# A streaming encoder step: Strassen's scheme moved from the down products of the FFN to its up products

## The chip, the cores and the metric

The program runs on one core of a Trainium2 chip. Five engines of the core matter here: TensorE (PE in the rows, with its weight loads as PEld), VectorE (DVE), ScalarE (ACT), GpSimd (POOL), and SyncE (SP), which issues the loads. The metric is the device time of one execution in microseconds (us), the median of several.

## The reference

Two layers of an encoder for 512 prompt frames and 64 sample frames that share every weight; all data are 32-bit floats. The change concerns only the FFN, which each layer computes twice:

```python
D_MODEL = 1024
...
D_FF = 2816
...
def rmsnorm(x, g):
    xf = x.astype(jnp.float32)
    y = xf * lax.rsqrt(jnp.mean(xf * xf, axis=-1, keepdims=True) + NORM_EPS)
    return (y * g.astype(jnp.float32)).astype(x.dtype)

def swiglu(u, w_up, w_down):
    gate, val = jnp.split(u @ w_up, 2, axis=-1)
    return (jax.nn.silu(gate) * val) @ w_down
...
    h = x + 0.5 * swiglu(rmsnorm(x, w['ffn1_norm']), w['ffn1_up'], w['ffn1_down'])
```

Between the two FFNs stand the attention and recurrence heads and an output projection, behind the second one a gated embedding.

## The kernel before

**Tiling.** Everything is kept transposed: 128 features on the partitions, the 576 tokens in the free dimension, in two halves of 288 (HALF). The state `h` is 8 such tiles (KD). A product's 128 output features for 288 tokens fill one PSUM bank, and the 8 banks are dealt out in pairs.

**Precision.** Each 32-bit operand is split into a rounded part and a rest, and a product is three matmuls: hi times hi, hi times lo, lo times hi. For weights ScalarE writes `w_hi` (a Copy that rounds) and VectorE `w_lo` (raw minus `w_hi`); for the input ScalarE writes `xg_hi` (h times gain) and VectorE `xg_lo`. A weight chunk is 1024 wide. There are 4 slots for split chunks, and `step(n)` on either engine splits the chunk three ahead of the one that TensorE uses (AHEAD). Raw chunks come from SyncE's queue into `w_raw`.

**The FFN.** D_FF is 22 pairs: a gate tile and a value tile of 128 features each, in groups of 8, 8 and 6 (FF_GROUPS). For each group the up products of all its pairs are computed (`dense`, 96 matmuls a pair), then the down products of these hidden features, 8 output tiles, added to `h` with the factor one half. The norm's inverse root `r` is applied to the up products when VectorE reads them from PSUM (`scaled`). ScalarE's silu and VectorE's product of gate and value follow, then the split of that hidden tile.

**Strassen's scheme** (the Winograd form: 7 block products in place of 8) is used in the down products of the two groups of 8. A pair of output tiles times two halves of the hidden features is a 2 x 2 block matrix A11 to A22; the hidden features by token halves are B11 to B22. GpSimd forms the weight sums S1 to S4 (`combine_weights`) and the hidden sums T1 to T4 (`combine_hidden`). `down_pair` computes P1 to P7, 84 matmuls for a pair of tiles, and `add_product` adds each into the output quarters it belongs to, 14 additions of 128 x 288. The group of 6 uses plain down products.

**What sets the order.** Each engine runs its own hand-written sequence, and semaphores tie them together: `made` (TensorE finished a tile), `drained` (VectorE has read it, so the banks are free), `whi_ready` and `wlo_ready` (a split chunk), `s_done` (a weight sum). An instruction that waits holds up everything behind it on its engine. At each FFN's start the input tiles are split one by one as the tiles before them (`out0` to `out7`, or `gate0` to `gate7`) enter `h`; GpSimd sums their squares for the norm (`squares`).

## Time and profile before

| | us |
|---|---|
| median of 3 executions | 2404.86 (2403.54 to 2408.2) |
| the profiled execution | 2412.24 |
| its span, first to last instruction | 2410.5 |
| TensorE busy | 2358.1 (98%) |
| VectorE busy | 1479.1 (61%) |
| ScalarE busy | 850.8 (35%) |
| GpSimd busy | 600.6 (25%) |

The mean granted TensorE clock of the span is 0.997 of full speed. A row of a timeline gives the start in us from the span's start, the time from the first start to the last end of the instructions merged in it, engine, line, operation, output and inputs, and their number; what stands in brackets is the idle time of the engine before it and what ended it. Matmuls overlap, so their recorded durations are longer than their spacing. VectorE's and ScalarE's rows overlap too: the next instruction can start some 0.09 us before the recorded end of the one before.

### The profile page before, as it was taken

To read this page: it belongs to the slowest core of one execution; us is meant where nothing else is said; L and a number is where in the kernel's file an instruction comes from. 1 tells how busy PE (TensorE), PEld (TensorE's weight loads), DVE (VectorE), ACT (ScalarE), POOL (GpSimd) and SP (SyncE) were. 2 spreads that over 40 slices of the span, in tenths; PEclk is the share of its full clock that TensorE was granted. 3 is DMA by queue.
4 is the path that set the end of the run, shared out by engine and by line. 5 is a ranking of instruction groups with operands and counts; after the bars stand their busy time and mean duration, and the time that the engine had idled before them with its cause. 6 is when DMAs were issued, how large, how long until landed. Compare 5 with 4: busy or idle time off the path is not lost. (4 is left out here: it accounts for less than half of the span.)

```text
span 2410.5 us, 44172 instructions
## 1 busy us (share of the span) xinstructions
PE 2358.1 (98%) x18814; PEld 2287.3 (95%) x18814; DVE 1479.1 (61%) x1998; ACT 850.8 (35%) x1259; POOL 600.6 (25%) x450
## 2 busy tenths in 40 slices
PE   8999999999999999999999999999989999999997
PEld 8999999987799999999999999999967999999997
DVE  6574755787545574845656658457865457657466
ACT  4332323435533332323333323234366233223231
POOL 0331503101131422404305123040021415023043
PEclk9999999999999999999999999999999999999999
...
GB/s 158 70 100 84 79 121 96 80 62 50 1 62 79 79 97 96 71 100 102 81 79 70 106 87 86 102 105 71 63 32 1 86 75 77 97 78 107 87 88 66
DMA packets 60306, 194.53 MB, mean 81 GB/s; under 512 B 9137, under 2 KB 13489, under 8 KB 60153
## 3 DMA queue, kind: packets, MB, share of 16 engines
...
## 5 line engine op out<-in xcount | busy, mean ns | idle before, releaser
L1730 PE MATMUL ps<-xg_hi,w_hi 128*128 128x288 f32 x3616 | 779.1, 297 | 12.7 <-DVE w_lo L1013 11.0
L1730 PE MATMUL ps<-xg_hi,w_lo 128*128 128x288 f32 x3616 | 774.3, 296 | 0.0
L1730 PE MATMUL ps<-xg_lo,w_hi 128*128 128x288 f32 x3616 | 774.1, 296 | 0.0
L1730 PEld LDWEIGHTS ps<-xg_hi,w_hi 128*128 128x128 f32 x3616 | 582.8, 189 | 16.7 <-DVE w_lo L1013 11.0
L1730 PEld LDWEIGHTS ps<-xg_lo,w_hi 128*128 128x128 f32 x3616 | 583.2, 189 | 0.0
L1730 PEld LDWEIGHTS ps<-xg_hi,w_lo 128*128 128x128 f32 x3616 | 582.9, 189 | 0.0
L1013 DVE TENSOR_TENSOR w_lo<-w_raw,w_hi 128x1024 fp32r<-128x1024 f32 x280 | 356.7, 1275 | 199.8 <-ACT w_hi L703 199.5
L703 ACT ACTIVATE w_hi<-w_raw 128x1024 fp32r<-128x1024 f32 x280 | 292.9, 1047 | 148.9 <-PE ps L1730 67.4
L1752 PE MATMUL ps<-ops_hi,w_hi 128*128 128x288 f32 x896 | 264.8, 296 | 0.0
L1752 PE MATMUL ps<-ops_lo,w_hi 128*128 128x288 f32 x896 | 264.4, 295 | 0.0
L1752 PE MATMUL ps<-ops_hi,w_lo 128*128 128x288 f32 x896 | 263.4, 294 | 0.0
L1647 POOL TENSOR_TENSOR raw_s<-raw_s 128x512 f32<-128x512 f32 x128 | 192.0, 1513 | 90.5 <-DVE w_lo L1018 43.3
L1018 DVE TENSOR_TENSOR w_lo<-raw_s,w_hi 128x1024 fp32r<-128x1024 f32 (+1 forms) x128 | 172.9, 1351 | 40.0 <-ACT w_hi L706 40.0
L1104 DVE SCALAR_TENSOR_TENSOR h<-ps,h 128x288 f32<-128x288 f32 (+3 forms) x224 | 168.4, 752 | 9.5 <-DVE h L1104 0.5
L706 ACT ACTIVATE w_hi<-raw_s 128x1024 fp32r<-128x1024 f32 (+1 forms) x128 | 119.0, 948 | 153.7 <-POOL raw_s L1647 104.2
L1752 PEld LDWEIGHTS ps<-ops_hi,w_hi 128*128 128x128 f32 x896 | 168.7, 188 | 2.2 <-DVE w_lo L1018 1.3
L1752 PEld LDWEIGHTS ps<-ops_hi,w_lo 128*128 128x128 f32 x896 | 168.4, 188 | 0.0
L1752 PEld LDWEIGHTS ps<-ops_lo,w_hi 128*128 128x128 f32 x896 | 168.2, 188 | 0.0
L1654 POOL TENSOR_TENSOR ops_raw<-keep 128x288 f32<-128x288 f32 x32 | 25.8, 807 | 460.5 <-DVE keep L1149 460.5
L1730 PE MATMUL ps<-hid_hi,w_hi 128*128 128x288 f32 x640 | 137.3, 296 | 0.0
L1730 PE MATMUL ps<-hid_hi,w_lo 128*128 128x288 f32 x640 | 137.0, 296 | 0.0
L1730 PE MATMUL ps<-hid_lo,w_hi 128*128 128x288 f32 x640 | 137.0, 296 | 0.0
...
## 6 DMA issues: line engine op xcount, KB each, us to landing
...
```

The lines of the kernel that those rows point to most:

```text
L703: act.activation(w_hi[:, s, :], raw_home(name), ACT.Copy).then_inc(whi_ready.sem, 1)
L706: act.activation(item_slot(w_hi, n, count), item_raw(q, i), ACT.Copy).then_inc(whi_ready.sem, 1)
L1013: dve.tensor_tensor(w_lo[:, s, :], raw_home(ITEM[n]), w_hi[:, s, :].bitcast(F32), ALU.subtract).then_inc(wlo_ready.sem, 1)
L1018: dve.tensor_tensor(item_slot(w_lo, n, count), item_raw(q, i), item_slot(w_hi, n, count).bitcast(F32), ALU.subtract).then_inc(wlo_ready.se ...
L1104: ins = dve.scalar_tensor_tensor(to, src, 0.5, to, ALU.mult, ALU.add)
L1647: pool.tensor_tensor(W(to), W(x), W(y), op).then_inc(s_done.sem, 1)
L1654: pool.tensor_tensor(ops_raw[:, T1, k, :], keep[:, k, HALF:TOK], keep[:, k, 0:HALF], ALU.subtract).then_inc(t_done.sem, 1)
L1730: ins = pe.matmul(ps[:, bank(u) + c, 0:HALF], w, m[:, k, c * HALF:(c + 1) * HALF], start=(k == kts[0] and i == 0), stop=(k == kts[-1] and ...
L1752: ins = pe.matmul(ps[:, product_bank(v0, i), 0:HALF], w, x[:, op, k, :], start=(k == 0 and e == 0), stop=(k == 3 and e == 2))
```

## The change

The seven-product scheme moves. All 22 up pairs of each FFN are computed by it, and all down products are plain. A pair's block matrix now has gate and value tile as its rows and the two halves of the 1024 input features as its columns. The block operands of the input (`x_hi`, `x_lo`: B11, T1, B21, B22, T3, T2, T4) are built once per FFN, tile by tile as `h` is completed: from the first four tiles B11 and T1, from each of the last four with its partner the other five (`operand_hi` on ScalarE, `operand_sums` and `operand_lo` on VectorE). The weight sums on GpSimd (`combine`) are made for every up pair.

The seven products of a pair go through 6 banks in rotation. ScalarE copies P1 to SBUF (`p1`); VectorE adds the others in a chain (`add`): u2 = P1 + P6, gate = P1 + P2 and u2 + P5 + P3, u3 = u2 + P7, value = u3 + P4 and u3 + P5. It scales gate and value by the inverse root, which now stands in PSUM (`r_psum`, the two other banks; the `reciprocal` writes it there in the first pair of the FFN), and multiplies silu(gate) with value. ScalarE writes `hid_hi`; `hid_lo`, VectorE's before, is GpSimd's. Order on the queues: VectorE ends pair t-1 (`rest`) inside pair t, and ScalarE's `hidden(t - 1)` stands ahead of the first weight split of pair t+1. TensorE's loops over pairs are written out. The first pair of an FFN uses another order of the products. Some loads move: the gains (`par`) go after the operands, `p_raw` and the mixer's inputs behind the last up pair.

```diff
-PARTS = 6
-PAIR_ITEMS = 4
-PRODUCTS = (("P1", 0, "A11", B11, (0, 1, 2, 3)), ("P5", 0, "S1", T1, (1, 3)), ("P2", 1, "A12", B21, (0,)),
-            ("P3", 1, "S4", B22, (1,)), ("P6", 2, "S2", T2, (1, 2, 3)), ("P4", 2, "A22", T4, (2,)),
-            ("P7", 3, "S3", T3, (2, 3)))
...
+ITEM_PARTS = (("A11", "A12"), ("S2", "S1"), ("S4", "S3"), ("A22",))
+PAIR_ITEMS = len(ITEM_PARTS)
+PRODUCT = dict(P1=(0, "A11", B11), P2=(0, "A12", B21), P6=(1, "S2", T2), P5=(1, "S1", T1), P3=(2, "S4", B22),
+               P7=(2, "S3", T3), P4=(3, "A22", T4))
+FIRST_ORDER = ("P1", "P5", "P2", "P3", "P6", "P7", "P4")
+ORDER = ("P1", "P2", "P6", "P5", "P3", "P7", "P4")
+SUMS = dict(P2=1, P6=2, P3=4, P7=5, P5=6, P4=7)
+FFN_BANKS = 6
...
+                both = slice(B21, B22 + 1)
+                act.activation(x_raw[:, both, k, :], halves(h[:, t, :]), ACT.Copy, scale=scale).then_inc(x_scaled.sem, 1)
+                act.activation(to.x_hi[:, both, k, :], halves(h[:, t, :]), ACT.Copy, scale=scale).then_inc(xop_hi.sem, 1)
+                act.wait_ge(x_half.sem, x_half.at(L, operands(f) + 4 + 3 * (t - 3)))
+                act.activation(to.x_hi[:, T3:T4 + 1, k, :], x_raw[:, T3:T4 + 1, k, :], ACT.Copy).then_inc(xop_hi.sem, 1)
...
+                    def hidden(t):
+
+                        p = hid_before(f, g) + t
+                        act.wait_ge(prod_done.sem, prod_done.at(L, p + 1))
+                        act.activation(halves(m.hid_hi[:, t, :]), m.c[p % 2][:, 2:4, :], ACT.Copy) \
+                           .then_inc(hidhi_ready.sem, 1)
...
+                        p, n = hid_before(f, g) + t, CH[f"{f}.{g}.pair{t}.0"]
                         step(L, n)
...
+                        if t:
+                            gated(t - 1)
+                        act.wait_ge(up_made.sem, up_made.at(L, OPS * p + 1))
+                        if p:
+                            act.wait_ge(c_step.sem, c_step.at(L, OPS * (p - 1) + 2))
+                        act.activation(p1[:, :], ps[:, OPS * t % FFN_BANKS, 0:HALF], ACT.Copy).then_inc(p1_done.sem, 1)
+                        if t:
+                            hidden(t - 1)
+                        step(L, n + 1)
+                        step(L, n + 2)
...
+                scale = par[:, gain + k:gain + k + 1]
+                dve.wait_ge(x_scaled.sem, x_scaled.at(L, operands(f) // 4 + t - 3))
+                dve.scalar_tensor_tensor(x_raw[:, T3, k, :], h[:, k, HALF:TOK], scale, x_raw[:, B22, k, :],
+                                         ALU.mult, ALU.subtract).then_inc(x_half.sem, 1)
+                dve.wait_ge(x_half.sem, done + 1)
+                dve.scalar_tensor_tensor(x_raw[:, T2, k, :], h[:, k, 0:HALF], scale, x_raw[:, T3, k, :],
+                                         ALU.mult, ALU.subtract).then_inc(x_half.sem, 1)
+                dve.wait_ge(x_half.sem, done + 2)
+                dve.tensor_tensor(x_raw[:, T4, k, :], x_raw[:, B21, k, :], x_raw[:, T2, k, :], ALU.subtract) \
+                   .then_inc(x_half.sem, 1)
+
...
+                dve.wait_ge(x_half.sem, x_half.at(L, operands(f) + 4 + 3 * (t - 3)))
+                for i, ops in enumerate((slice(B21, B22 + 1), slice(T3, T4 + 1))):
+                    dve.wait_ge(xop_hi.sem, done + i + 1)
+                    dve.tensor_tensor(x_lo[:, ops, k, :], x_raw[:, ops, k, :], to.x_hi[:, ops, k, :].bitcast(F32),
+                                      ALU.subtract).then_inc(xop_ready.sem, 1)
...
+                    def add(t, name, out, other, no):
+
+                        p, order = hid_before(f, g) + t, order_of(f, g, t)
+                        j = order.index(name)
+                        dve.wait_ge(up_made.sem, up_made.at(L, OPS * p + j + 1))
+                        dve.tensor_tensor(out, ps[:, (OPS * t + j) % FFN_BANKS, 0:HALF], other, ALU.add) \
+                           .then_inc(c_step.sem, 1)
+
+                    def summed(t, no):
+                        dve.wait_ge(c_step.sem, c_step.at(L, OPS * (hid_before(f, g) + t) + no))
...
+                    def rest(t):
+
+                        p = hid_before(f, g) + t
+                        c = m.c[p % 2]
+                        summed(t, 5)
+                        add(t, "P4", c[:, 2, :], u3[:, :], 7)
+                        summed(t, 7)
+                        dve.tensor_tensor(c[:, 2:4, :], c[:, 2:4, :], r_psum, ALU.mult).then_inc(v_ready.sem, 1)
+                        dve.wait_ge(v_ready.sem, v_ready.at(L, p + 1))
+                        dve.wait_ge(silu_done.sem, silu_done.at(L, p + 1))
+                        dve.tensor_tensor(c[:, 2:4, :], c[:, 0:2, :], c[:, 2:4, :], ALU.mult).then_inc(prod_done.sem, 1)
...
+                        if t:
+                            rest(t - 1)
+                        dve.wait_ge(p1_done.sem, p1_done.at(L, p + 1))
+                        if p >= 2:
+                            dve.wait_ge(hid_ready.sem, hid_ready.at(L, p - 1))
+                        add(t, "P2", c[:, 0, :], p1[:, :], 1)
+                        step(L, n + 1)
+                        add(t, "P6", u2[:, :], p1[:, :], 2)
+                        summed(t, 2)
+                        add(t, "P5", c[:, 1, :], u2[:, :], 3)
+                        step(L, n + 2)
+                        summed(t, 3)
+                        add(t, "P3", c[:, 1, :], c[:, 1, :], 4)
+                        if g == 0 and t == 0:
+                            add(t, "P7", u3[:, :], u2[:, :], 5)
+                            summed(t, 5)
+                            add(t, "P5", c[:, 3, :], u3[:, :], 6)
+                            dve.wait_ge(root_done.sem, root_done.at(L, 1 if f == "ffn1" else 5))
+                            dve.reciprocal(r_psum, halves(r[:, :])).then_inc(drained.sem, 1)
+                            dve.wait_ge(drained.sem, drained.at(L, US[f"{f}.norm"] + 1))
+                        summed(t, 4)
+                        dve.tensor_tensor(c[:, 0:2, :], c[:, 0:2, :], r_psum, ALU.mult).then_inc(g_ready.sem, 1)
+                        if not (g == 0 and t == 0):
+                            add(t, "P7", u3[:, :], u2[:, :], 5)
+                            summed(t, 5)
+                            add(t, "P5", c[:, 3, :], u3[:, :], 6)
+                        step(L, n + 3)
+                    rest(pairs - 1)
...
+            def hidden_lo(L, f, g, t):
+
+                p = hid_before(f, g) + t
+                pool.wait_ge(hidhi_ready.sem, hidhi_ready.at(L, p + 1))
+                pool.tensor_tensor(halves(m.hid_lo[:, t, :]), m.c[p % 2][:, 2:4, :],
+                                   halves(m.hid_hi[:, t, :].bitcast(F32)), ALU.subtract).then_inc(hid_ready.sem, 1)
...
+                for g, pairs in enumerate(FF_GROUPS):
+                    for t in range(pairs):
+                        if t + 1 < pairs:
+                            combine(L, f, g, t + 1, (0, 1))
+                        if t:
+                            hidden_lo(L, f, g, t - 1)
+                        if t + 1 < pairs:
+                            combine(L, f, g, t + 1, (2, 3))
+                    hidden_lo(L, f, g, pairs - 1)
+                    if g + 1 < len(FF_GROUPS):
+                        combine(L, f, g + 1, 0, range(4))
...
+            def bank_wait(L, f, g, t, i):
+
+                if i >= FFN_BANKS:
+                    t, j = divmod(i - FFN_BANKS, OPS)
+                    p, name = hid_before(f, g) + t, order_of(f, g, t)[j]
+                    if name == "P1":
+                        pe.wait_ge(p1_done.sem, p1_done.at(L, p + 1))
+                    pe.wait_ge(c_step.sem, c_step.at(L, OPS * p + SUMS.get(name, 2)))
+                elif g:
...
+            def up_pair(L, f, g, t):
+
+                p, n = hid_before(f, g) + t, CH[f"{f}.{g}.pair{t}.0"]
+                first = g == 0 and t == 0
+                for j, name in enumerate(order_of(f, g, t)):
+                    item, weight, op = PRODUCT[name]
+                    i, s = OPS * t + j, (n + item) % W_SLOTS
+                    pe.wait_ge(wlo_ready.sem, wlo_ready.at(L, n + item + 1))
+                    bank_wait(L, f, g, t, i)
+                    off = item_place(t, item, weight) * (CHUNK_W // 2)
+                    ready_at = operands(f) + (1 if op == B11 else 2 if op == T1 else 9 if op in (B21, B22) else 10)
+                    for k in range(KD // 2):
+                        if first:
+                            pe.wait_ge(xop_ready.sem, xop_ready.at(L, ready_at + 2 * k))
+                        wh, wl = (w[:, s, off + P * k:off + P * k + P] for w in (w_hi, w_lo))
+                        for e, (w, x) in enumerate(((wh, m.x_hi), (wh, x_lo), (wl, m.x_hi))):
+                            ins = pe.matmul(ps[:, i % FFN_BANKS, 0:HALF], w, x[:, op, k, :],
+                                            start=(k == 0 and e == 0), stop=(k == KD // 2 - 1 and e == 2))
+                    ins.then_inc(up_made.sem, 1)
+                    if first and j == 4:
+                        norm(L, f"{f}.norm", L * 32 + (8 if f == "ffn1" else 24))
+
```

The three engines below serve an up pair in the steady state of a first group. VectorE, one pair before: the gate tile scaled, the last hidden rests of the pair before, a weight rest, the value tile scaled, the product, its hidden rests, a weight rest.

```order
L1041 TENSOR_TENSOR gates_108<-ps,r 128x576
L1124 TENSOR_TENSOR ops_lo<-ops_raw,ops_hi_107 128x288
L1013 TENSOR_TENSOR w_lo<-w_raw,w_hi 128x1024
L1041 TENSOR_TENSOR p_raw<-ps,r 128x576
L1149 TENSOR_TENSOR p_raw<-gates_108,p_raw 128x576
L1160 TENSOR_TENSOR ops_lo<-p_raw,ops_hi_107 128x2x288
L1013 TENSOR_TENSOR w_lo<-w_raw,w_hi 128x1024
```

After, from one product of gate and value on (`c_even`, `c_odd` hold gate and value of even and odd pairs, `u_81` is u2, `u_82` u3, `p_80` is p1); the P4 sum, the scaling of value and the next product follow:

```order
L1177 TENSOR_TENSOR c_even_110<-c_even_110 128x576
L1161 TENSOR_TENSOR c_odd<-ps,p_80 128x288
L1047 TENSOR_TENSOR w_lo<-raw_s_75,w_hi 128x1024
L1161 TENSOR_TENSOR u_81<-ps,p_80 128x288
L1161 TENSOR_TENSOR c_odd<-ps,u_81 128x288
L1047 TENSOR_TENSOR w_lo<-raw_s_75,w_hi 128x1024
L1161 TENSOR_TENSOR c_odd<-ps,c_odd 128x288
L1204 TENSOR_TENSOR c_odd<-c_odd,ps 128x576
L1161 TENSOR_TENSOR u_82<-ps,u_81 128x288
L1161 TENSOR_TENSOR c_odd<-ps,u_82 128x288
L1047 TENSOR_TENSOR w_lo<-raw_s_75,w_hi 128x1024
L1047 TENSOR_TENSOR w_lo<-raw_s_75,w_hi 128x512
```

The weight rests per pair go from two to four (one half-wide), and seven sums from PSUM stand between them.

ScalarE, one pair before (weight splits, the split of hidden blocks, silu):

```order
L703 ACTIVATE w_hi<-w_raw 128x1024
L773 ACTIVATE ops_hi_107<-p_raw 128x2x288
L703 ACTIVATE w_hi<-w_raw 128x1024
L750 ACTIVATE ops_hi_107<-ops_raw 128x3x288
L763 ACTIVATE gates_108<-gates_108 128x576
```

After, from the three weight splits of one pair to the next's:

```order
L725 ACTIVATE w_hi<-raw_s_76 128x1024 x3
L725 ACTIVATE w_hi<-raw_s_76 128x512
L781 ACTIVATE c_even_110<-c_even_110 128x576
L798 ACTIVATE p_80<-ps 128x288
L787 ACTIVATE hid_hi_107<-c_even_110 128x576
L725 ACTIVATE w_hi<-raw_s_75 128x1024 x3
```

The split of the hidden tile (`hid_hi`) now stands directly ahead of three weight splits, and a copy of P1 is new.

GpSimd before, at the end of an up stage of 8 and into the down stage: weight sums, and the sums of hidden blocks.

```order
L1647 TENSOR_TENSOR raw_s_75<-raw_s_75 128x512 x4
L1659 TENSOR_TENSOR ops_raw<-keep,p_raw 128x288
L1661 TENSOR_TENSOR ops_raw<-keep,ops_raw 128x288
L1663 TENSOR_TENSOR ops_raw<-p_raw,ops_raw 128x288
L1659 TENSOR_TENSOR ops_raw<-keep,p_raw 128x288
```

After, two up pairs: two weight sums of the pair after next or of the next (`raw_s_75` and `raw_s_76` alternate), and the rest of the hidden tile between them.

```order
L1687 TENSOR_TENSOR raw_s_76<-raw_s_76 128x512 x2
L1693 TENSOR_TENSOR hid_lo_108<-c_odd,hid_hi_107 128x576
L1687 TENSOR_TENSOR raw_s_76<-raw_s_76 128x512 x2
L1687 TENSOR_TENSOR raw_s_75<-raw_s_75 128x512 x2
L1693 TENSOR_TENSOR hid_lo_108<-c_even_110,hid_hi_107 128x576
L1687 TENSOR_TENSOR raw_s_75<-raw_s_75 128x512 x2
```

Four weight sums and one 576-wide subtraction fall to GpSimd in every up pair, where the up stage had only the hidden sums before.

## Rows read from the trace of the kernel before

**Rows 1.** The page, part 1: busy us (share of span) xinstructions, all engines.

```profile
PE 2358.1 (98%) x18814; PEld 2287.3 (95%) x18814; DVE 1479.1 (61%) x1998; ACT 850.8 (35%) x1259; POOL 600.6 (25%) x450
```

**Rows 2.** Chain of waits, second layer's second FFN: start, us, engine and line.

```profile
1930.99 89.59 PE ps L1730 x672
...
2065.32 102.61 PE ps L1730 x768
2167.93 44.75 PE ps L1752 x336
2212.68 128.32 PE ps L1730 x960
```

**Rows 3.** Windows by stage: us; busy of PE, PEld, DVE, ACT, POOL; clock, DMA.

```profile
2065.30:2167.90 102.60, 102.60 (x770) 102.60 (x770) 49.88 (x55) 29.88 (x39) 20.32 (x17) 1.00 0.26 87
2167.90:2212.60 44.70, 44.70 (x337) 44.27 (x335) 40.89 (x45) 15.37 (x17) 21.05 (x15) 1.00 0.24 83
```

**Rows 4.** Timeline of VectorE, two Strassen down stages: start, us, operation, count.

```profile
2058.24 0.68 DVE L1018 TENSOR_TENSOR w_lo<-raw_s,w_hi 128x512 fp32r<-128x512 f32 x1
...
2179.74 2.33 DVE L1018 TENSOR_TENSOR w_lo<-raw_s,w_hi 128x1024 fp32r<-128x1024 f32 x1 [1.49 <-ACT w_hi L706]
...
2183.52 1.22 DVE L1018 TENSOR_TENSOR w_lo<-raw_s,w_hi 128x1024 fp32r<-128x1024 f32 x1
2184.65 0.75 DVE L1104 SCALAR_TENSOR_TENSOR h<-ps,h 128x576 f32<-128x576 f32 x1
2185.32 1.33 DVE L1018 TENSOR_TENSOR w_lo<-raw_s,w_hi 128x512 fp32r<-128x512 f32 x1
2186.57 2.21 DVE L1104 SCALAR_TENSOR_TENSOR h<-ps,h 128x1152 f32<-128x1152 f32 x2
2188.69 1.46 DVE L1018 TENSOR_TENSOR w_lo<-raw_s,w_hi 128x1024 fp32r<-128x1024 f32 x1
2190.08 1.01 DVE L1104 SCALAR_TENSOR_TENSOR h<-ps,h 128x288 f32<-128x288 f32 x2
...
2193.66 1.22 DVE L1018 TENSOR_TENSOR w_lo<-raw_s,w_hi 128x1024 fp32r<-128x1024 f32 x1
```

**Rows 5.** Timeline of GpSimd, the later of these stages.

```profile
2179.68 1.31 POOL L1647 TENSOR_TENSOR raw_s<-raw_s 128x512 f32<-128x512 f32 x1
2184.81 4.26 POOL L1647 TENSOR_TENSOR raw_s<-raw_s 128x512 f32<-128x512 f32 x3 [3.82 <-DVE w_lo L1018]
```

**Rows 6.** Timeline of VectorE, a plain up stage, one value tile.

```profile
2129.57 0.76 DVE L1041 TENSOR_TENSOR p_raw<-ps,r 128x576 f32<-128x576 f32 x1 [2.72 <-PE ps L1730]
2130.36 0.76 DVE L1149 TENSOR_TENSOR p_raw<-gates,p_raw 128x576 f32<-128x576 f32 x1
2131.88 0.76 DVE L1160 TENSOR_TENSOR ops_lo<-p_raw,ops_hi 128x576 fp32r<-128x576 f32 x1 [0.75 <-ACT ops_hi L773]
```

**Rows 7.** Timeline of ScalarE at the same tile.

```profile
2131.16 0.69 ACT L773 ACTIVATE ops_hi<-p_raw 128x576 fp32r<-128x576 f32 x1 [5.56 <-DVE p_raw L1149]
2131.75 1.04 ACT L703 ACTIVATE w_hi<-w_raw 128x1024 fp32r<-128x1024 f32 x1
```

**Rows 8.** Timeline of VectorE, a plain down stage, last group.

```profile
2306.69 1.22 DVE L1013 TENSOR_TENSOR w_lo<-w_raw,w_hi 128x1024 fp32r<-128x1024 f32 x1 [1.07 <-ACT w_hi L703]
...
2328.81 2.43 DVE L1045 SCALAR_TENSOR_TENSOR xg_lo<-h,par,xg_hi 128x576 fp32r<-128x576 f32 x2
```

**Rows 9.** Timeline of GpSimd at the same places.

```profile
2306.71 2.49 POOL L1608 TENSOR_TENSOR acc<-acc,sq 128x576 f32<-128x576 f32 x1
...
2328.98 1.66 POOL L1606 TENSOR_TENSOR sq<-h 128x576 f32<-128x576 f32 x1 [0.57 <-DVE h L1189]
```

**Rows 10.** Timeline of VectorE: the program's start; a later inverse root.

```profile
10.85 5.19 DVE L1045 SCALAR_TENSOR_TENSOR xg_lo<-h,par,xg_hi 128x576 fp32r<-128x576 f32 x7
...
1931.80 3.75 DVE L1035 RECIPROCAL r<-r 128x576 f32<-128x576 f32 x1 [5.76 <-ACT r L716]
```

**Rows 11.** Timeline of ScalarE, the program's start.

```profile
16.81 4.70 ACT L732 ACTIVATE sq<-h 128x576 f32<-128x576 f32 x8
```

645 lines of the change are left out of this document (268 added, 377 removed).

## The prediction

> **What bounds the kernel now.** The page's busy times come first [rows 1]: TensorE is busy 98% of the span, and its 18,814 matmuls are what the span is made of. The chain of waits says the same of one FFN [rows 2]: one unbroken run of TensorE, 768 matmuls of a plain up stage in 102.61 us and 336 of a Strassen down stage in 44.75 us, so 0.133 us a matmul in both. The windows by stage then show who could take over [rows 3]: in an up stage VectorE works 49.9 of 102.6 us, in a Strassen down stage 40.9 of 44.7. There it is nearly full, and TensorE still does not wait. The timelines of VectorE and GpSimd [rows 4 to 9] give the price of each operation and show what happens when the two work at once. All of the prediction hangs on those.
>
> **TensorE's own work.** A plain up pair is 96 matmuls (2 tiles x 8 k x 3 x 2), 12.8 us; seven products are 7 x 4 x 3 = 84, 11.2 us. For 22 pairs that is 35.2 us less per FFN. Two down stages go from 336 to 384 matmuls, +6.4 us each. Net 168 matmuls or 22.4 us per FFN, 90 us in four. That is the gain if nothing else is late. The other four banked products per pair need much more of VectorE, so I laid one pair out row by row.
>
> **VectorE's work for a pair after the change.** Prices, start to start of the next: w_lo of 1024 wide 1.13 (2183.52 to 2184.65), of 512 wide 0.60 (0.68 alone), a scaling by a PSUM operand 576 wide 0.67 (0.75 recorded), a sum 288 wide 0.36, or 0.55 where it needs the sum just before (two in 1.01) [rows 4]; a 576-wide operation that needs the one before starts 0.79 after it [rows 6]. So 3 x 1.13 + 0.60 for the weights, seven sums with two dependent ones 2.9, two scalings and the product with their waits 2.4: 9.3 us. It would fit into 11.2.
>
> **Two things stretch it.** First, ScalarE's order. Behind the product of gate and value (say it ends at 0) stands hid_hi, and only behind that the w_hi of the next pair's first item; ScalarE starts 0.04 after its releaser, and the two take 0.59 and 1.04 [rows 6, 7]. So w_hi is there at 1.68. VectorE has one sum to do meanwhile, until 0.36, then waits 1.3 us. Second, VectorE and GpSimd hold each other up when both read two SBUF operands. A w_lo that begins at 2179.74 under GpSimd's 1.31 us sum takes 2.33 us, 1.08 after that sum ends; one of 512 wide takes 1.33 in place of 0.68; sums with a PSUM operand run through unhurt (0.75, with GpSimd busy) [rows 4, 5]. It works the other way too: GpSimd's 576-wide sum lasts 2.49, 1.29 after the w_lo ends, and between two VectorE operations in a row GpSimd gets its turn: 2.43 for two of 0.81, with its own 1.66 between [rows 8, 9]. The change keeps four weight sums per pair there (1.2 each when blocked) and adds hid_lo (priced as that 1.29 to 1.42).
>
> Laid end to end, from a product's end at 0, TensorE ahead: hid_lo 0.8 to 2.2 on GpSimd; first w_lo wants to start at 1.7, ends at 3.3; P6 and P5 sums to 4.2; GpSimd's third weight sum 3.3 to 4.5, second w_lo 4.5 to 5.6; P3, gate scaling, P7, P5 to 7.7; GpSimd's fourth sum 5.6 to 6.7, which the next w_hi needs (6.8 to 7.8); GpSimd's next pair's first sum 6.8 to 8.1; third w_lo 8.1 to 9.2; GpSimd's second sum 9.2 to 10.4; fourth w_lo to 10.9; P4, scaling, product to **12.9 us**. Of this 2.4 us are waits for GpSimd (0.5, 0.35, 0.25, 1.25) and 1.6 for ScalarE. TensorE is not in the loop: it needs 11.2, and its waits for banks (P4 for the P6 sum, P6 for the last P5 sum) fall inside. So a pair takes 12.9, as long as the plain pair of 12.8, and the 35 us are gone.
>
> **A group and an FFN.** From TensorE's first product of a group, the first gate-value product ends at 15.2 (P4 at 11.2, then the fourth w_lo, a sum, a scaling, the product, each late behind GpSimd). In a group of 8 five full turns follow (64.7), then 11.7 and 10.6 without GpSimd's sums; hid_hi and hid_lo 2.2, the last k of the first down tile 0.8, seven down tiles of 6.4: 150.1 us against 147.4 [rows 2], +2.7. A group of 6: 15.2 + 38.8 + 11.7 + 10.6 + 2.2 + 0.8 + 33.6 = 112.9 against 115.2 (864 matmuls), -2.3. In the first group the inverse root, 3.75 us [rows 10], now stands between the sums of pair 0 with nothing to hide it: TensorE's norm stands behind the fifth product, ScalarE's root is there at 11.2, VectorE's inverse at 15.3, and only then follow the gate scaling, the third and fourth w_lo, and rest of the pair. The first product ends at 19.8 in place of 15.2, and the group costs +6.5. Sum +6.9 per FFN, **+28 us** in four.
>
> **The starts of the FFNs.** Operands were xg_hi and xg_lo, one VectorE operation of 0.81 a tile. Now an out tile of the second half costs VectorE the sum into h (to 0.8 after TensorE), a w_lo (1.9), three chained half-width combinations with GpSimd's square and its sum between them (3.3, 4.9, 5.5), the rests of B21 and B22 (6.2) and, behind ScalarE's copy, of the other three blocks (7.6). That is more than TensorE's 6.4, and the weight sums of pair 0 fall between the fifth and the sixth tile and push that tile to 10.3. Tile by tile the lag grows: B21 of the last tile is ready 12.4 us after the last out tile. P2 needs it for its last k, while P1, P5 and three k of P2 cover 4.4: 8 us of wait, twice. Behind the gate tiles (sigmoid, product and sum more) I get 10 us, once. At the start of the program the operands run on ScalarE and VectorE in turn, about 3.3 us for each of four tiles, and the squares (4.70) and their sums come after: a first product 19 us later than now, when the rests took 5.19 for seven tiles [rows 10, 11]. Together **+45 us**. Bounds: none of it if all hid under P1, P5 and the norm (0), twice as much if each step also waits for GpSimd (90); I take the worked value.
>
> Costed at nothing: the loads of p_raw and the mixer's operands now wait on SyncE for the last up pair, and the loads of down6 and down7 queue behind them; VectorE first splits down6 three tiles of 4.8 later, and that cover is gone only if they take over 14 us. The load of par stands ahead of up8 and waits for the operands; up8 is wanted four pairs later. TensorE's loops are written out now; the looped stage and the written-out Strassen stage both show 0.133. Gone with the old scheme are the hidden blocks' combinations on GpSimd and the product-by-product sums into h; the down stages then ask 1.13 + 0.67 of VectorE in 6.4 us and bound nothing.
>
> **The sum.** Profiled execution 2412.24 (span 2410.5) + 28 + 45 = 2485; it lies 7.4 above the median of 2404.86, so **2478 us** for the median, +3%.
>
> **What the Trainium skill says.** Its page Perfetto Trace Analysis, section Optimizing Scalar/DVE Operations, warns that moving operations between VectorE and GpSimd might not help because they share an SBUF read port; that speaks against hid_lo's move, and rows 4, 5, 8 and 9 agree. By it the sum is the forecast; if the engines were independent here, the second rival below.
>
> **Rivals.**
> *A shorter turn.* The worst wait, 1.25, arises where the third and fourth w_lo follow each other and GpSimd slips in between. If GpSimd's second sum came later, the turn is 11.7: 52 full turns x 1.2 = 62 us less, 2416. For it: that sum depends on the first and is issued only 0.1 before. Against it: rows 8 and 9, where GpSimd slipped in.
> *TensorE stays the bound, and it is faster.* If the port costs nothing the same layout gives 10.9, under 11.2. It decides at a turn of 11.2. Then -90 and the starts +45 remain: 2360. For it: in the Strassen down stage VectorE's turn is 10.1 us (2183.52 to 2193.66) with the same four sums, and TensorE never waits [rows 3, 4]. Against it: there no w_hi waited behind a VectorE product, and GpSimd had no hid_lo.
> *Worse starts.* Waits of 8 us and more could let TensorE's clock fall, and operand tiles could each lose another turn to GpSimd: +35, 2513.
>
> **Chances.** Forecast 0.57 (its own range 2445 to 2503), shorter turn 0.14 (2403 to 2440), TensorE-bound 0.19 (2340 to 2400), worse 0.10 (2503 and up). The range 2360 to 2503 leaves out half of the second rival and the last, 0.2. A measurement of this kernel can tell about 0.2% (4.8 us) from no change: faster 0.19 (the second rival), same 0.05 (the lower end of the first), slower 0.76.
>
> **What the new profile would show.** Right: up pairs 12.7 to 13.1 us apart, TensorE idle 1.7 a pair with VectorE (w_lo or a sum) as releaser, w_lo means of 1.7 or more, VectorE waiting over 1 us for w_hi behind each product; stalls of about 8 us in each FFN's second product. Wrong: up pairs 11.2 apart and TensorE still at 98%; then the port or ScalarE's order was misjudged. If pairs match but the total does not, the starts were mis-sized.

## The result, and the profile after

The changed kernel takes **2523.24 us** (median of 4, 2520.46 to 2523.7) against 2404.2 of the kernel before timed beside it: ratio 1.0489, 95% interval 1.0471 to 1.0508. It is slower, as forecast (2478), but by 119 us where 73 were forecast, and 20 us beyond the upper end of the range (2503). The profiled run has a span of 2521.6 us, 111.1 more than before; the mean granted clock is 0.982 (0.997 before). The steps below are compared span with span.

The page, part 1 (answers [rows 1]; busy us, share of the span, instructions):

```profile
PE 2306.0 (91%) x18142; PEld 2216.2 (88%) x18142; DVE 1791.4 (71%) x2510; ACT 957.1 (38%) x1443; POOL 1016.0 (40%) x634
```

TensorE has 672 instructions fewer, as counted, and 52 us less to do, but it now waits: 91% busy. Of the 90 us that its fewer matmuls are worth, a part already went into matmuls that ran at half speed (the paragraph on the clock below). VectorE gained 312 us of busy time, GpSimd 415.

What TensorE waited for in the FFNs (waits of the engine; us in total, times, longest):

```profile
PE ps L1827 <- DVE u L1161: 77.0, 66, 2.0
PE ps L1827 <- DVE x_lo L1109: 42.7, 9, 8.5
PE ps L1775 <- POOL hid_lo L1693: 25.9, 12, 3.4
PE ps L1827 <- DVE w_lo L1047: 13.4, 1, 13.4
```

The first row is the wait for the P6 sum (`u`), about 1.5 us in each full pair and 0.4 in a pair at a group's end. The second is the operands at the starts of the FFNs. The third is the last hidden tile of each of the 12 groups: 3.1 to 3.4 us in the four groups of 6, 1.5 to 1.7 in the eight groups of 8. The fourth is the program's first weights (10.99 before).

Stages of the last FFN, by windows (columns as in [rows 3]): its start and first pair, and the up stage of the second group:

```profile
2007.40:2038.60 31.20, 21.99 (x150) 21.31 (x149) 30.20 (x30) 14.04 (x18) 15.69 (x10) 0.84 0.13 40
...
2173.60:2270.50 96.90, 90.30 (x672) 88.83 (x671) 80.33 (x106) 38.75 (x53) 56.91 (x31) 1.00 0.24 81
```

VectorE works 80 of 97 us in an up stage where it had 50 of 103, TensorE 90 of 97. GpSimd works 57 where it had 20. In the start VectorE is busy for 30.2 of 31.2 us, and the clock is 0.84.

**One turn.** VectorE's timeline over a full pair, from product to product (answers [rows 4, 6]; start, us, operation; `c_odd` and `c_even` hold gate and value, `u` u2 or u3, `p` P1):

```profile
2201.00 0.76 DVE L1177 TENSOR_TENSOR c_odd<-c_odd 128x576 f32<-128x576 f32 x1
...
2203.46 1.62 DVE L1047 TENSOR_TENSOR w_lo<-raw_s,w_hi 128x1024 fp32r<-128x1024 f32 x1 [1.33 <-ACT w_hi L725]
2205.00 0.45 DVE L1161 TENSOR_TENSOR u<-ps,p 128x288 f32<-128x288 f32 x1
...
2205.86 1.45 DVE L1047 TENSOR_TENSOR w_lo<-raw_s,w_hi 128x1024 fp32r<-128x1024 f32 x1
...
2209.72 2.92 DVE L1047 TENSOR_TENSOR w_lo<-raw_s,w_hi 128x1024 fp32r<-128x1024 f32 x2 [0.40 <-ACT w_hi L725]
...
2213.84 0.76 DVE L1177 TENSOR_TENSOR c_even<-c_even 128x576 f32<-128x576 f32 x1
```

GpSimd in the same turn (answers [rows 5]), `hid_lo` and then four sums, two of them of the pair after:

```profile
2202.55 1.44 POOL L1693 TENSOR_TENSOR hid_lo<-c_odd,hid_hi 128x576 fp32r<-128x576 f32 x1 [3.30 <-ACT hid_hi L787]
2203.96 8.14 POOL L1687 TENSOR_TENSOR raw_s<-raw_s 128x512 f32<-128x512 f32 x4
```

ScalarE in the same turn (answers [rows 7]):

```profile
2201.79 0.69 ACT L787 ACTIVATE hid_hi<-c_odd 128x576 fp32r<-128x576 f32 x1 [3.56 <-DVE c_odd L1177]
...
2208.63 1.58 ACT L725 ACTIVATE w_hi<-raw_s 128x1024 fp32r<-128x1024 f32 x2 [4.25 <-POOL raw_s L1687]
```

From product to product, 2201.00 to 2213.84, it is 12.84 us. Step by step as the prediction laid it out: ScalarE is at 2201.79 with hid_hi and only then at w_hi, so VectorE idles 1.33 us (the brackets of the second row). The first w_lo takes 1.62 where 1.13 is its price, held up by hid_lo, the second 1.45, held up by a weight sum, the third and fourth together 2.92 where 1.73 is their price; ahead of the third VectorE waits 0.40 for a w_hi whose engine had been idle for 4.25 until that pair's fourth sum was there. The sums from PSUM take 0.45 whatever GpSimd does (0.44 to 0.46 for all 616 of them).

**Groups.** From the chain of waits, TensorE's first product of the second and of the third group (start, us, engine and line):

```profile
2173.60 6.36 PE ps L1827 x48
...
2324.04 6.36 PE ps L1827 x48
```

A group of 8 takes 150.44 us (2173.60 to 2324.04). The last group goes from there to 2439.2, 115.2.

**The last FFN's start.** VectorE, from the next-to-last operand tile on (`h` is the sum of the out tile, L1087 to L1093 are the three chained combinations, `x_lo` the rests of the operand blocks):

```profile
2006.17 0.74 DVE L1574 TENSOR_TENSOR h<-ps,h 128x576 f32<-128x576 f32 x1
...
2011.00 0.46 DVE L1093 TENSOR_TENSOR x_raw<-x_raw 128x288 f32<-128x288 f32 x1
...
2013.43 0.75 DVE L1574 TENSOR_TENSOR h<-ps,h 128x576 f32<-128x576 f32 x1
...
2015.22 1.40 DVE L1087 SCALAR_TENSOR_TENSOR x_raw<-h,par,x_raw 128x288 f32<-128x288 f32 x1
2016.66 1.53 DVE L1090 SCALAR_TENSOR_TENSOR x_raw<-h,par,x_raw 128x288 f32<-128x288 f32 x1
2018.23 1.40 DVE L1093 TENSOR_TENSOR x_raw<-x_raw 128x288 f32<-128x288 f32 x1
2019.67 3.75 DVE L1109 TENSOR_TENSOR x_lo<-x_raw,x_hi 128x576 fp32r<-128x576 f32 x2
```

GpSimd beside the last of these tiles (square and sum for the norm, then the weight sums of the FFN's second pair):

```profile
2014.26 2.06 POOL L1647 TENSOR_TENSOR sq<-h 128x576 f32<-128x576 f32 x1 [3.60 <-DVE h L1574]
2016.39 1.49 POOL L1649 TENSOR_TENSOR acc<-acc,sq 128x576 f32<-128x576 f32 x1
2017.85 2.91 POOL L1687 TENSOR_TENSOR raw_s<-raw_s 128x512 f32<-128x512 f32 x2
2020.93 3.64 POOL L1687 TENSOR_TENSOR raw_s<-raw_s 128x512 f32<-128x512 f32 x2 [0.17 <-POOL raw_s L1687]
```

TensorE's two waits for these operands, the last two k of P2:

```profile
2012.31 0.40 PE L1827 MATMUL ps<-x_hi,w_hi 128*128 128x288 f32 x1 [0.76 <-DVE x_lo L1109]
...
2021.43 0.61 PE L1827 MATMUL ps<-x_hi,w_hi 128*128 128x288 f32 x1 [8.45 <-DVE x_lo L1109]
```

And the granted clock there (windows: us, TensorE's busy time and count, granted clock, DMA):

```profile
2018.00:2020.00 2.00, 0.00 (x0) 0.50 0.00 0
...
2022.00:2024.00 2.00, 2.00 (x11) 0.50 0.00 0
2024.00:2026.00 2.00, 2.00 (x14) 0.80 0.00 0
```

The three combinations of the last tile take 1.40, 1.53 and 1.40 us; alone they take 0.5 (e14 below). Beside the first two run GpSimd's square and its sum, as the prediction had laid them. Beside the third and the rests run weight sums of the second pair, which it had not laid there; in the tile before, the third combination took 0.46. The tiles come 7.3 us apart (2006.17 to 2013.43), TensorE's every 6.4. So TensorE waits 0.76 and 8.45 us for the last two operands, and behind the longer wait it runs at half its clock (1.2 in place of 2.4 GHz) for over 3 us.

### The profile page after: what moved, and what is told of

Its sections match the earlier page's. It is cut to its first block and busy times, and to the rows that moved or that the text cites. A ratio compares the mean times of both kernels' runs of the same rounds, so it can differ in the third digit from the quotient of the medians.

```text
span 2521.6 us, 44445 instructions
## 1 busy us (share of the span) xinstructions
PE 2306.0 (91%) x18142; PEld 2216.2 (88%) x18142; DVE 1791.4 (71%) x2510; ACT 957.1 (38%) x1443; POOL 1016.0 (40%) x634
## 5 line engine op out<-in xcount | busy, mean ns | idle before, releaser
L1827 PE MATMUL ps<-x_hi,w_hi 128*128 128x288 f32 x2464 | 739.2, 300 | 137.5 <-DVE u L1161 77.0
L1827 PE MATMUL ps<-x_lo,w_hi 128*128 128x288 f32 x2464 | 733.7, 298 | 0.0
L1827 PE MATMUL ps<-x_hi,w_lo 128*128 128x288 f32 x2464 | 730.9, 297 | 0.0
L1827 PEld LDWEIGHTS ps<-x_hi,w_hi 128*128 128x128 f32 x2464 | 469.8, 191 | 155.3 <-DVE w_lo L1047 97.0
L1047 DVE TENSOR_TENSOR w_lo<-raw_s,w_hi 128x1024 fp32r<-128x1024 f32 x352 | 491.3, 1414 | 132.7 <-ACT w_hi L725 132.7
L1827 PEld LDWEIGHTS ps<-x_hi,w_lo 128*128 128x128 f32 x2464 | 469.5, 191 | 0.0
L1827 PEld LDWEIGHTS ps<-x_lo,w_hi 128*128 128x128 f32 x2464 | 469.3, 190 | 0.2
L1775 PE MATMUL ps<-hid_hi,w_hi 128*128 128x288 f32 x1664 | 361.2, 299 | 29.1 <-POOL hid_lo L1693 25.9
L1775 PE MATMUL ps<-xg_hi,w_hi 128*128 128x288 f32 x800 | 175.0, 300 | 3.7 <-DVE pp L1591 3.3
L1775 PE MATMUL ps<-xg_hi,w_lo 128*128 128x288 f32 x800 | 171.9, 297 | 0.0
L1775 PE MATMUL ps<-xg_lo,w_hi 128*128 128x288 f32 x800 | 171.5, 296 | 0.0
```

The lines of the kernel that those rows point to most:

```text
L1047: dve.tensor_tensor(item_slot(w_lo, n, count), item_raw(t, i), item_slot(w_hi, n, count).bitcast(F32), ALU.subtract).then_inc(wlo_ready.se ...
L1775: ins = pe.matmul(ps[:, bank(u) + c, 0:HALF], w, m[:, k, c * HALF:(c + 1) * HALF], start=(k == kts[0] and i == 0), stop=(k == kts[-1] and ...
L1827: ins = pe.matmul(ps[:, i % FFN_BANKS, 0:HALF], w, x[:, op, k, :], start=(k == 0 and e == 0), stop=(k == KD // 2 - 1 and e == 2))
```

## The experiments

Each kernel was timed beside the kernel before on one chip, whose median was 2408 to 2412 us there, so ratios are compared (after the change: 1.0489). Beside the changed kernel that median was 2404, and e13 and e16, which only add products to it, came out at its time but at a ratio of 1.0463; so a difference of some 0.3% against the changed kernel is not read as one. "Turn" is the time from one product of gate and value to the next on VectorE in a full pair of a second group; "last turns" are the two at a group's end, in which GpSimd's weight sums run out.

| kernel | us | ratio (95%) | turn | last turns |
|---|---|---|---|---|
| after the change | 2523.2 | 1.0489 (1.0471 to 1.0508) | 12.84 | 11.7, 11.1 |
| e1_sums_first | 2535.5 | 1.0524 (1.0505 to 1.0543) | 12.92 | 12.1, 11.1 |
| e2_split_first | 2474.6 | 1.0279 (1.0261 to 1.0297) | 12.42 | 11.3, 9.3 |
| e3_both_orders | 2413.1 | 1.0025 (1.0015 to 1.0035) | 11.49 | 10.7, 9.3 |
| e4_tiny_sums | 2391.4 | 0.9930 (0.9904 to 0.9955) | 11.11 | 11.1, 11.1 |
| e5_two_tiles | 2489.3 | 1.0319 (1.0289 to 1.0350) | 12.84 | 11.7, 11.1 |
| e6_b_first | 2528.8 | 1.0482 (1.0449 to 1.0514) | 12.84 | 11.7, 11.1 |
| e7_hidlo_vector | 2488.4 | 1.0317 (1.0295 to 1.0338) | 12.53 | 11.7, 10.7 |
| e8_tiny_squares | 2503.2 | 1.0377 (1.0347 to 1.0407) | 12.84 | 11.7, 11.1 |
| e11_spread | 2397.5 | 0.9946 (0.9929 to 0.9964) | 11.10 | 10.6, 10.5 |
| e13_busy_wait | 2523.0 | 1.0463 (1.0441 to 1.0484) | 12.83 | 11.7, 11.1 |
| e14_squares | 2377.3 | 0.9862 (0.9842 to 0.9882) | 11.10 | 10.6, 10.5 |
| e16_full_wait | 2521.3 | 1.0463 (1.0439 to 1.0487) | 12.83 | 11.7, 11.1 |

### e1_sums_first: GpSimd's sums ahead of hid_lo

```diff
-                            combine(L, f, g, t + 1, (0, 1))
+                            combine(L, f, g, t + 1, range(4))
                         if t:
                             hidden_lo(L, f, g, t - 1)
-                        if t + 1 < pairs:
-                            combine(L, f, g, t + 1, (2, 3))
```

> GpSimd's queue reordered: all four weight sums of the next pair stand ahead of hid_lo of the pair before; nothing else changes. Theory A (the up pair's turn of 12.84 us is VectorE's 9.3 us of work, plus waits for ScalarE, plus holding-up between VectorE and GpSimd, and the fourth sum comes late because hid_lo stands ahead of the third): the sums then fall beside the P4 sum, the scaling and the PSUM sums, w_hi of the third item is no longer late, and the turn becomes 11.2 to 11.6; 52 full turns x 1.3 = about 70 us, so some 2450 us. Rival C (VectorE is simply full with the four banked products more, whatever the order): turn over 12.5, 2505 us or more.

The turn did not fall; it is 12.92, which by its number is what rival C had named. e3 and e4 below tell the two apart; the rows already show where the time went. VectorE's rows around the product, and GpSimd's beside them:

```profile
2112.43 2.66 DVE L1047 TENSOR_TENSOR w_lo<-raw_s,w_hi 128x1024 fp32r<-128x1024 f32 x2
...
2115.49 0.75 DVE L1174 TENSOR_TENSOR c_odd<-c_odd,ps 128x576 f32<-128x576 f32 x1
2116.28 1.83 DVE L1177 TENSOR_TENSOR c_odd<-c_odd 128x576 f32<-128x576 f32 x1
```

```profile
2110.67 2.74 POOL L1687 TENSOR_TENSOR raw_s<-raw_s 128x512 f32<-128x512 f32 x2 [3.24 <-DVE w_lo L1047]
2114.57 2.93 POOL L1687 TENSOR_TENSOR raw_s<-raw_s 128x512 f32<-128x512 f32 x2 [1.16 <-DVE w_lo L1047]
```

The third w_hi is no longer late, as expected. But the sums that were set free now meet two other instructions: the third w_lo (2.66 for two that cost 1.73) and the product, 1.83 in place of 0.76, because the second sum of the pair begun at 2114.57 runs at that time. The expectation placed these sums beside the P4 sum and the scaling and overlooked that two sums, 2.9 us, are longer than these two, 1.3 us. A reordering that only moves the collision gains nothing.

### e2_split_first: w_hi ahead of hid_hi

```diff
-                        if t:
-                            hidden(t - 1)
                         step(L, n + 1)
+                        if t:
+                            hidden(t - 1)
                         step(L, n + 2)
```

> ScalarE's queue reordered alone: w_hi of the next pair's first item ahead of hid_hi. Theory A: VectorE's 1.33 us wait behind the product goes, but GpSimd's third and fourth sums still stand behind hid_lo, so the wait for w_hi of the third item grows; turn 12.0 to 12.6, 2480 to 2510 us. If ScalarE's order alone sets the turn (rival B), it falls by the full 1.3 to 11.5 and the run to about 2455.

The turn is 12.42, within the range and far from rival B. The run is faster than expected, since the last turns of a group fell as well (9.3 in place of 11.1), which the expectation had left out: 12 groups x 2.2 = 26 us.

### e3_both_orders

The two edits above together.

> Both reorderings together. Theory A: VectorE's turn falls under TensorE's 11.2, which then is the turn; 52 x 1.64 = 85 us and a part of the 3.4 us waits at the twelve group ends go: 2410 to 2435 us. Rival C: no more than 20 us gained.

2413 us, within the range: each of the two orders hides what the other would gain. The turn of 11.49 is just above TensorE's 11.2, under which it had been expected; the collisions of e1 at the third w_lo and the product are still there.

### e4_tiny_sums: no weight sums

```diff
-            at = item_quarters(t, i)
+            at = sorted(quarter(t, x) for x in ("A11 A12", "A21 A22", "A21 A12", "A22")[i].split())
...
-                    pool.tensor_tensor(W(to), W(x), W(y), op).then_inc(s_done.sem, 1)
+                    pool.tensor_tensor(W(to)[:, 0:8], W(x)[:, 0:8], W(y)[:, 0:8], op).then_inc(s_done.sem, 1)
```

> The weight sums are left out: GpSimd sums 8 columns only, and items two and three are split from raw quarters; VectorE, ScalarE and TensorE do the same instructions as after the change. Theory A: without GpSimd's 641 us of sums the turn is max(11.2, 10.9 + 0.4 for hid_lo) = 11.2 to 11.4, about 2430 to 2445 us. Rival C: VectorE's own work is the limit, the turn stays over 12.3.

The turn is 11.11, TensorE's own, with VectorE's and ScalarE's instructions and ScalarE's order as after the change. So VectorE is not too full; what took the 12.84 is GpSimd's sums, by what they hold up and by what waits for them. The run is some 40 us below the range: the sums also lay in the starts, where TensorE now waits 25.8 us for operands in place of 42.7, and at the group ends its waits for hid_lo fall from 25.9 to 8.0.

```profile
PE ps L1827 <- DVE x_lo L1109: 25.8, 7, 5.7
```

### e7_hidlo_vector: hid_lo back on VectorE

```diff
                         add(t, "P2", c[:, 0, :], p1[:, :], 1)
+                        if t:
+                            hidden_lo(t - 1)
                         step(L, n + 1)
```

(with `hidden_lo` as in GpSimd's code, which no longer has it.)

> One part of the change undone: hid_lo back on VectorE, behind the P2 sum, in the 1.3 us in which it waits for w_hi; all else as after the change. Theory: the 0.5 us by which hid_lo holds up the first w_lo goes; but GpSimd's third and fourth sums, no longer behind hid_lo, move to the product as they did in e1 (turn 12.92), so the turn is 12.3 to 12.6 and the run 2485 to 2510 us. If hid_lo on GpSimd were the main cost of the change, the turn would fall to 11.4 and the run to 2450; if VectorE had no room for it, 13.1 and 2535.

12.53 and 2488: as expected. That part of the change costs 0.3 us a turn, 16 us in 52 turns; the waits for the last hid_lo fall from 25.9 to 17.4 us as well, and the last turns by 0.5 us a group. So hid_lo's move is a part of the loss, some 35 us of the run, but not the main one. In the trace the product is again 1.83 us long under a sum.

### e11_spread: the sums dealt out

ScalarE's order of e2, hid_lo on VectorE, and:

```diff
+                        step(L, n + 1)
                         dve.wait_ge(p1_done.sem, p1_done.at(L, p + 1))
-                        add(t, "P2", c[:, 0, :], p1[:, :], 1)
-                        step(L, n + 1)
...
+                            hidden_lo(t - 1)
                         step(L, n + 2)
+                        add(t, "P2", c[:, 0, :], p1[:, :], 3)
...
+                            combine(L, f, g, t + 1, (0, 1, 2))
+                            if t:
+                                pool.wait_ge(hidhi_ready.sem, hidhi_ready.at(L, p + 1))
+                            combine(L, f, g, t + 1, (3,))
```

> The weight split ahead of hid_hi on ScalarE as before in e2, and the pair's work dealt out so that GpSimd's sums meet as few two-operand instructions of VectorE as can be: hid_lo back on VectorE (behind the P5 sum), the P2 sum moved behind the second w_lo, three weight sums in a row and the fourth behind hid_hi of the pair before. Theory: what counts is how much of GpSimd's 4 x 1.2 us meets VectorE's weight rests and product; own work 9.9 and some 0.8 of meeting, under TensorE's 11.2: turn 11.1 to 11.3, below the 11.49 of both reorderings, 2390 to 2410 us. Rival: VectorE's 0.7 us more for hid_lo counts in full, turn 11.9 or more, 2430.

The turn is 11.10, TensorE's, and the run is 0.5% faster than the kernel before. VectorE around the product, with the third sum beside it:

```profile
2102.39 0.75 DVE L1181 TENSOR_TENSOR c_even<-c_even,ps 128x576 f32<-128x576 f32 x1
2103.18 0.76 DVE L1184 TENSOR_TENSOR c_even<-c_even 128x576 f32<-128x576 f32 x1
```

```profile
2101.47 1.68 POOL L1697 TENSOR_TENSOR raw_s<-raw_s 128x512 f32<-128x512 f32 x1 [1.17 <-DVE w_lo L1047]
```

One sum, and not two, lies beside the P4 sum and the scaling, and the product takes 0.76 again. The same instructions in number and size as after the change (hid_lo on another engine) give 12.84 or 11.10, by their order: by which of them meet, and by ScalarE's order, which e2 priced at 0.4 us a turn by itself.

### e5_two_tiles: the group ends

```diff
+                        if d < 2:
+                            dense(n, u, m.hid_hi, m.hid_lo, tuple(range(pairs - 1)), wait=wait, whole=tuple(range(pairs)))
+                            if d:
+                                pe.wait_ge(hid_ready.sem, hid_ready.at(L, hid_before(f, g) + pairs))
+                                for at in (n - 1, n):
+                                    dense(at, u - (n - at), m.hid_hi, m.hid_lo, (pairs - 1,),
...
```

> Only TensorE's order at the twelve group ends: the first two down tiles are computed for all hidden tiles but the last, then both get the last. Theory: the 3.4 us wait for the last hid_lo at each group end (29 us of waits under the chain's down line, plus about 1.7 us each at the half clock that the records show behind most of these waits) is filled with the second tile's work: 35 to 50 us less, 2475 to 2490. Rival: the second tile's weights are not split by then, and the wait stays: 2515 to 2523.

2489, at the range's end, and 1.7% by the ratios: the row of 25.9 us for `hid_lo` is gone from TensorE's waits, the turns are unchanged. The expectation's 3.4 us held for the four groups of 6 only, and a stretch at half clock stood behind five of the twelve group ends, not most; with the waits filled, none of the five is left.

### e6_b_first and e8_tiny_squares: the starts

e6 writes the rests of B21 and B22 first:

```diff
+                dve.scalar_tensor_tensor(x_lo[:, B21:B22 + 1, k, :], halves(h[:, t, :]), own,
...
                 scale = par[:, gain + k:gain + k + 1]
...
-                dve.tensor_tensor(x_raw[:, T4, k, :], x_raw[:, B21, k, :], x_raw[:, T2, k, :], ALU.subtract)
+                dve.tensor_tensor(x_raw[:, T4, k, :], x_raw[:, T4, k, :], x_raw[:, T2, k, :], ALU.subtract)
```

> Only the start of the FFNs: VectorE writes the rests of B21 and B22 ahead of the three chained combinations (which then start from a copy of their own). Theory: of the last tile B21 is ready about 4 us earlier, so P2 and P3 (3.2 us) run inside what was one wait, and P6 waits in their place: 1.5 to 3 us less per start, 6 to 12 us in four, 2511 to 2517. If the chain were all that holds P2 and nothing is late behind it, 4 us and a clock dip of 1.5 each: 2501.

Nothing gained: 1.0482 against 1.0489, 2528.8 us against 2523.2. TensorE's wait for the last operand fell from 8.45 to 6.76 us, but the whole start takes 32.7 us in place of 31.2. VectorE at the last tiles of that start:

```profile
2010.14 0.75 DVE L1583 TENSOR_TENSOR h<-ps,h 128x576 f32<-128x576 f32 x1
...
2018.32 0.75 DVE L1583 TENSOR_TENSOR h<-ps,h 128x576 f32<-128x576 f32 x1
```

The tiles now come 8.2 us apart (2010.14 to 2018.32) in place of 7.3. With the rests of B21 and B22 done first, VectorE has nothing left while ScalarE copies the other three blocks, and idles 1.06 us a tile; the lag adds up over the tiles, and what the new order gains at the last one is lost by then.

e8 leaves GpSimd's squares and their sums out, but for 8 columns:

```diff
-                pool.tensor_tensor(sq[:, :], h[:, t, :], h[:, t, :], ALU.mult).then_inc(sq_done.sem, 1)
+                pool.tensor_tensor(sq[:, 0:w], h[:, t, 0:w], h[:, t, 0:w], ALU.mult).then_inc(sq_done.sem, 1)
```

> GpSimd's squares behind the out and the gate tiles are left out but for 8 columns, so the norm is wrong; all else as after the change. Theory: the three chained combinations take 1.4 to 1.6 us each in the trace because GpSimd's squares come between them, and 0.5 alone; without them the lag of the last operand falls by 3 to 6 us at three of the four FFN starts, with a shorter stretch at half clock: 12 to 25 us less, 2498 to 2511. Rival (VectorE's own work per tile exceeds TensorE's 6.4 us, whatever GpSimd does): under 5 us.

2503 us and 1.1% by the ratios: within the range. The start of the second FFNs takes 24.4 and 27.5 us in place of 31.2: the lag at the starts is in good part GpSimd's squares and sums.

### e14_squares: the squares on ScalarE

```diff
                     operand_hi(L, "ffn2", t, PAR["ffn2"], m)
+                    squared(L, 1, t, "cq.norm")
```

(Built on e11. On ScalarE, `Square` into `sq`; GpSimd then only adds `sq` to `acc`; the same behind the gate tiles of the first layer.)

> e11 with the squares of the norm moved to ScalarE at three of the four FFN starts; GpSimd keeps one sum per tile there. Theory: leaving GpSimd's squares and sums out gave 20 us in e8; with one of two operations left it is 6 to 14 us: against e11's 2397.5 some 2384 to 2392, and against the kernel before 0.5% to 1% faster. Rival: ScalarE's work per tile becomes the late one: 2397 or more.

2377.3 us, 1.4% faster than the kernel before and better than expected. VectorE at the last two tiles of the last FFN's start:

```profile
1894.17 0.75 DVE L1595 TENSOR_TENSOR h<-ps,h 128x576 f32<-128x576 f32 x1
...
1900.09 0.75 DVE L1595 TENSOR_TENSOR h<-ps,h 128x576 f32<-128x576 f32 x1
...
1902.47 0.50 DVE L1098 SCALAR_TENSOR_TENSOR x_raw<-h,par,x_raw 128x288 f32<-128x288 f32 x1
1903.01 0.52 DVE L1101 SCALAR_TENSOR_TENSOR x_raw<-h,par,x_raw 128x288 f32<-128x288 f32 x1
1903.57 0.46 DVE L1104 TENSOR_TENSOR x_raw<-x_raw 128x288 f32<-128x288 f32 x1
```

The combinations are 0.54 apart, and the tiles 5.9 us, under TensorE's 6.4. GpSimd's sum now starts only when ScalarE's square is done, which is behind the chain, and the weight sums of the second pair stand behind that sum on GpSimd's queue (they begin at 1907.31), so neither meets the last tile's chain. The start of the second FFNs takes 25.8 us, about as little as with both operations left out.

### e13_busy_wait and e16_full_wait: the clock behind a wait

```diff
+                        if first and f == "ffn2" and name == "P2" and k == 3:
+                            free(L, US[f"{f}.norm"])
+                            for i2 in range(48):
+                                pe.matmul(ps[:, FFN_BANKS, 0:HALF], w_hi[:, n % W_SLOTS, 0:P], m.x_hi[:, B11, 0, :],
+                                          start=True, stop=True)
```

> Only in the two second FFNs: 48 products more, into the still unused banks of the norm, stand ahead of the operand for which TensorE waits 8.45 us in the first pair. They add work, not results. Theory: the half clock behind that wait (14 matmuls 0.24 us apart in place of 0.13) comes from TensorE having stood idle; with the wait filled the matmuls behind it are 0.13 apart and 1.5 us less are lost, twice: 2518 to 2521, within what a run can tell, so the granted clock by the window decides: 1.00 in the 4 us behind the wait in place of 0.50 to 0.80. Rival (the clock falls for another reason): it stays at a half there.

The clock fell all the same. TensorE's 48 products and its next one, and the clock:

```profile
2012.45 6.48 PE L1826 MATMUL ps<-x_hi,w_hi 128*128 128x288 f32 x48
2021.13 0.40 PE L1832 MATMUL ps<-x_hi,w_hi 128*128 128x288 f32 x1 [2.20 <-DVE x_lo L1109]
```

```profile
2020.00:2022.00 2.00, 0.87 (x5) 0.93 0.00 0
2022.00:2024.00 2.00, 2.00 (x10) 0.50 0.00 0
2024.00:2026.00 2.00, 2.00 (x13) 0.72 0.22 37
```

By the words of the expectation the rival won; but 2.2 us of the wait were left, and the fall came 0.5 us behind them. So the same was made with 62 products:

> As e13, but with 62 products more at the same place, so that next to nothing of the 8.7 us wait is left (in e13 48 of them left 2.2 us, and the clock fell 0.5 us after TensorE went on). Theory: what precedes the fall is that TensorE stood still; with under 0.4 us left the matmuls behind are 0.13 us apart and the granted clock of the windows there is 1.00; 1.5 us less at each of the two places, 2518 to 2523 for the run. Rival: the clock falls at this place whatever TensorE did before, 0.5 to 0.8 again in the 4 us behind the wait.

```profile
2010.08 8.33 PE L1826 MATMUL ps<-x_hi,w_hi 128*128 128x288 f32 x62
2018.80 0.40 PE L1832 MATMUL ps<-x_hi,w_hi 128*128 128x288 f32 x1 [0.39 <-DVE x_lo L1109]
```

```profile
2018.00:2020.00 2.00, 1.61 (x13) 1.00 0.00 0
2020.00:2022.00 2.00, 2.00 (x17) 1.00 0.00 0
```

With 0.39 us of wait left the granted clock stays at 1.00, at both places; the mean of the run is 0.986 in place of 0.982. At these two places the fall comes from TensorE standing still, and 2.2 us of that were enough. But the length of a wait does not settle it alone: after the change three of 58 waits of 1.3 to 2.2 us were followed by half clock. And in e16 the next wait behind each place, 2.06 us before 797.2 and 2.05 before 2039.2, is followed by a fall (0.60 and 0.55 in the two windows from 2040 to 2044), where after the change the clock there was 1.00. So the falls moved on by 20 us rather than went, and no gain in time shows (2521.3 us against 2523.2). What decides which of the short waits is followed by a fall stays open.

## Why the prediction was right in its sign and wrong in its size

**The bound** was named right: TensorE stops being it, and VectorE with ScalarE and GpSimd takes over in the up pairs.

**The turn** was forecast at 12.9 and is 12.84; without the sums 11.7 and 10.6, measured 11.7 and 11.1; the single waits are those of the prediction (ScalarE 1.33, w_lo behind hid_lo 1.62, third and fourth w_lo 2.92). One of its signs did not come: the mean w_lo is 1.43 us (1.37 where it is 512 wide), not 1.7 or more. Both rivals on the turn fall: 11.7 did not come about, nor 11.2 with TensorE as bound. e4 and e11 show what decides it: 11.1 as soon as the sums are gone, or meet less.

**The port.** The prediction's reading of rows 4, 5, 8 and 9, that VectorE and GpSimd hold each other up when both read two SBUF operands, is what e1, e4 and e11 tell apart. The Trainium skill, page SBUF — State Buffer, section Who interferes with whom, says that a VectorE instruction with two SBUF inputs contends with a GpSimd instruction that reads SBUF, and that the port pair they share is an exclusive lock; the trace agrees, with 1.83 us for a product of 0.76, and with 0.45 for each sum from PSUM, whatever GpSimd did.

**A group.** A group of 8 was forecast at 150.1 and takes 150.44. A group of 6 was forecast at 112.9 and takes 115.2: behind the wait of 3.1 to 3.4 us for the last hid_lo TensorE runs at half clock for about 3 us, 1.4 to 1.7 us lost, which the sum had left out. From each FFN's first product to its end it is 402.0, 400.5, 399.0 and 400.6 us, in place of 398.1 (411.0 of before, plus 6.9, less the 19.8 to the first product): the term of +28 us is +38.

**The starts** are the step that failed: the pairs match and the total does not, the prediction's own sign for it. From the first product of TensorE in an FFN to the first product of gate and value it takes 31.2 us in the second FFNs (2007.42 to 2038.57 in the last) where 19.8 + 8 were forecast, 37.5 in layer two's first FFN (19.8 + 10), and at the program's start 46.9 from where TensorE began before (10.99 to 57.85; 19.8 + 19). So 11.4, 11.4, 17.7 and 27.1 in place of 8, 8, 10 and 19: +45 is +68. The rest of the 111, some 6 us, lies between the FFNs; 3.3 of it is a wait for the embedding's second half, which TensorE did not have before, since VectorE, busy with operands, copies out its products later.

Two things were wrong in that term. The first is the lag per tile. In the second FFNs the tiles before the last went nearly as laid out, 7.3, 10.5 and 7.3 us where 7.6, 10.3 and 7.6 were worked out. But the prediction left the second pair's weight sums out beside the last tile: B21 is ready 7.9 us after that tile's sum into h starts (2013.43 to 2021.37) where 6.2 were worked out, and in the last FFN TensorE waits 9.2 us in two waits in place of 8. In e14, where neither the square and its sum nor these weight sums meet that tile, it is 4.7; no run moved the weight sums alone. In layer two's first FFN the waits are 14.4 us in place of 10. At the program's start the first weights come 2.4 us later than before, and the four tiles 4.7, 5.4 and 3.5 us apart in place of 3.3. The second is the clock, of which the sum had nothing; only the third rival named it.

**The clock.** In windows of 2 us over the whole span, TensorE's busy time times what the granted clock lacks of 1 sums up to 23.2 us, against 1.7 before. (Before 28 us the windows read 1.00 although the matmuls are 0.24 us apart there too; what is lost there is not in this sum.) Some 18 of it lie where TensorE is the late one, behind the waits of the starts, of five group ends and of the embedding's second half; the other 5 lie in the program's first operands and in two pairs, where VectorE is later anyway. By this reckoning, which no run tested as a whole, that is close to half of the 38 us by which the span exceeds the forecast (2483.5); the rest is mostly longer waits at the starts. e16 ties the fall to the wait in the second FFNs' starts, and e5 at the group ends, where no fall is left once the waits are filled; at the program's start and in layer two's first FFN it is the same row, a fall behind a wait, and was not tried.

**The rivals.** What came is the third, worse starts, at 2513 with a chance of 0.10; it came 10 us worse than it was priced, and the range had been drawn to leave it out. Of its two conditions, the clock behind the long waits is in the rows at every start, and operand tiles that lose another turn to GpSimd are there at the last tile, not at each. The terms costed at nothing held: no load shows among TensorE's longer waits, and the inverse root into PSUM takes 3.75 us as it did into SBUF.

What stays open: at the program's start TensorE's matmuls are 0.24 us apart, half speed, until 41.6 us (before until 16.4), and ScalarE and VectorE take turns at the last four tiles, 3.5 to 5.4 us each; no experiment changed that.
